# Layer norm of the convolution branch in three steps on three buffers, tail loads moved forward, a changed gate column order and a ring of four tiles for the last stores

**Profile.** One profiled execution on the slowest core, in us unless ns is written; L12 is line 12 of the kernel. 1 busy time (PEld: TensorE's weight loads), 2 busy tenths in 40 slices (PEclk: granted clock), 3 DMA queues, 4 the chain that ended last, 5 costly groups with the idle time before them and its releaser, 6 DMA issues.

```text
span 1747.1 us, 26751 instructions; the slowest of 8 cores (1725.8 to 1747.1 us)
## 1 busy us (share of the span) xinstructions
PE 1382.5 (79%) x7527; PEld 653.8 (37%) x7672; DVE 900.6 (52%) x1451; ACT 716.1 (41%) x1174; POOL 439.0 (25%) x526
## 2 busy tenths in 40 slices
PE   2766699969999998787999876679996468773895
PEld 1433344334434443342444333335552134441342
DVE  2544343245444334465675756745673267763643
ACT  3544254456644454464332325522234223334231
POOL 2311233523123432412334231200002000124022
PEclk9878899979999999898999998979997679996998
DMA  9255632573334112774435337698862677964666
GB/s 208 92 140 125 109 85 71 101 147 99 97 92 99 43 37 49 192 232 164 107 90 132 100 89 239 207 209 210 227 186 67 179 194 205 227 151 83 189 111 107
DMA packets 178206, 239.72 MB, mean 137 GB/s; under 512 B 23656, under 2 KB 137064, under 8 KB 177168
## 3 DMA queue, kind: packets, MB, share of 16 engines
q1 hardware_dynamic: 113760, 140.64, 26.1%
q0 software_dynamic: 18736, 51.21, 19.1%
q10 hardware_dynamic: 45568, 46.16, 9.8%
HBM read 186.60 MB, written 82.61 MB: 154 GB/s over the span
## 4 chain that ended last, share of the span: by engine, by line
PE 47%; DMA 15%; DVE 12%; issue 11%; ACT 6%; POOL 4%; ACTq 2%; SPq 1%; DVEq 1%; POOLq 0%
PE pR L924 13%; PE pR L1069 10%; DMA out<-prep 6%; PE pXY L1026 3%; PE pS L998 3%; DMA buf<-conv 3%; DMA buf<-g 2%; PE pR L1049 2%; PE pR L936 2%; DVE buf L652 2%; DMA poolw<-e_pool_w 2%; POOL lnt L1841 2%; PE pR L1151 2%; ACT snst L1336 1%; DMA buf<-prep 1%
## 5 line engine op out<-in xcount | busy, mean ns | idle before, releaser
L924 PE MATMUL pR<-hT,Wr 128*128 128x512 bf16 x1237 | 311.7, 399 | 35.6 <-ACT hT L1200 14.5
L1069 PE MATMUL pR<-hT,buf 128*128 128x512 bf16 x1097 | 273.0, 399 | 30.1 <-DVE t L1618 21.8
L1362 ACT ACTIVATE PTt<-pS,biasb 128x1024 bf16<-128x1024 f32 (+3 forms) x160 | 157.7, 985 | 146.0 <-PE pS L1003 92.4
L924 PEld LDWEIGHTS pR<-hT,Wr 128*128 128x128 bf16 x1280 | 123.7, 102 | 184.5 <-issue 70.8
L1069 PEld LDWEIGHTS pR<-hT,buf 128*128 128x128 bf16 x1120 | 111.3, 101 | 162.7 <-issue 59.8
L1049 PE MATMUL pR<-Wr 128*128 128x512 bf16 x435 | 109.7, 400 | 33.9 <-DVE prep L1569 30.6
L1218 ACT ACTIVATE tb<-pR 128x512 f32<-128x512 f32 x120 | 71.2, 595 | 141.0 <-PE pR L924 65.6
L1787 POOL TENSOR_TENSOR ost<-ost,half 128x1 f32<-128x1 f32 x64 | 36.4, 570 | 354.2 <-DVE ost L1573 325.4
L1751 POOL TENSOR_TENSOR ul<-ul 128x526 f32<-128x526 f32 (+3 forms) x80 | 88.9, 1112 | 128.0 <-ACT ul L1344 110.2
L1382 ACT ACTIVATE prep<-pR 128x512 bf16<-128x512 f32 x94 | 55.8, 593 | 127.7 <-PE pR L1049 98.1
L1026 PE MATMUL pXY<-PTt,buf 128*64 128x512 bf16 (+3 forms) x640 | 91.7, 365 | 13.6 <-ACT PTt L1362 13.1
(11 more groups left out here) (250 smaller groups left out, 2457.7 us busy)
## 6 DMA issues: line engine op xcount, KB each, us to landing
xb<-x SPq DMA_DIRECT2D x64, 512.0 KB, 5.1
out<-prep SPq DMA_DIRECT2D x32, 512.0 KB, 3.6
buf<-cs ACTq DMA_DIRECT2D x128, 128.0 KB, 4.8
out<-prep POOLq DMA_DIRECT2D x32, 512.0 KB, 5.8
Wr<-e_w POOLq DMA_DIRECT2D x40, 256.0 KB, 8.5
buf<-o_w POOLq DMA_DIRECT2D x40, 256.0 KB, 5.4
buf<-mat ACTq DMA_DIRECT2D x64, 160.0 KB, 4.5
buf<-conv ACTq DMA_DIRECT2D x64, 160.0 KB, 5.7
```

What stands on the lines that cost most here:

```text
L924: ins = e.matmul(rb(it), lhsT=w[:, q, :], rhs=hT[:, q, c * 512:(c + 1) * 512], start=(q == 0), stop=(q == 7))
L1069: ins = e.matmul(rb(it), lhsT=w1[n % 8][:, q, :], rhs=hT[:, q, c * 512:(c + 1) * 512], start=(q == 0), stop=(q == 7))
L1362: e.activation(out=PT[g % 2][:, :, off:512], in_=pS[:, :].rearrange("p (h t) -> p h t", h=2)[:, :, off:512], func=AF.Exp, scale=scale, bia ...
```

**Timings so far.**

- time, median of 3 runs: 1775.34 us (1759.20 to 1777.93)
- the profiled execution: time / span of its slowest core: 1749.3 us / 1747.1 us
- spans of the 8 cores in it: 1725.8 to 1747.1 us
- TensorE matmul busy: 1382.5 us, 79% of the span
- VectorE / ScalarE / GpSimd busy: 52% / 41% / 25%
- chain that ended last, by engine: TensorE 47%, DMA 15%, VectorE 12%, issue 11%, ScalarE 6%, GpSimd 4%
- TensorE waits for the load of `poolw` in 0 to 60 us: one wait of 9.9 us, ending at about 43 us
- busy tenths of TensorE in 40 slices of 43.7 us: 2766699969999998787999876679996468773895

**Task.**

```python
def conformer_conv(a, gl, dw, ln_g, ln_b, pw):
    g = a * jax.nn.sigmoid(gl)
    c = depthwise_conv(g, dw)                      # 31 taps, causal
    mu = jnp.mean(c, axis=-1, keepdims=True)       # over 512 channels
    var = jnp.mean(jnp.square(c - mu), axis=-1, keepdims=True)
    n = (c - mu) * lax.rsqrt(var + EPS) * ln_g + ln_b
    return jax.nn.silu(n) @ pw

def odd_mixer(h, ...):
    su, gc, ca, cb, gd = split(h @ w_in)
    y = s5_ssm(su, ...)
    ya, yb = split(y @ glu_w + glu_b)
    ssm_out = ya * jax.nn.sigmoid(yb) * jax.nn.silu(gc)
    conv_out = conformer_conv(ca, cb, dw, ln_g, ln_b, pw) * jax.nn.silu(gd)
    return concatenate([ssm_out, conv_out]) @ w_out

# both layers: h = rms_norm(x, pre_g); x = x + rms_norm(mixer(h), post_g)
# x is (16, 2048, 1024) float32
```

**Modification.**

- The layer norm's item is split in three, so that the three engines meet the piece at three places of the list: `ln` (GpSimd, the subtraction), `lm` (VectorE, the product) and `la` (ScalarE and the store). `lnt` becomes three buffers, and the subtraction of piece n waits for piece n-3 to be finished. The square root (`lsq`) and the reciprocal (`lrc`) become items of their own.
- The loads of the first three blocks of b = 1's groups stand right behind `lrc` of b = 0 and no longer behind the whole stage.
- For b = 1 the `gd` products run block by block of tokens (c outer), and the loads `yl` and `gl` of b = 0's tail stand behind single items of that stage. The `gl` loads of b = 1 stand among the outputs of b = 0.
- In phase 6 the groups of b = 1 are spread over the whole tail; before, the loads and the first four groups stood ahead of it.
- The output tiles of layer 1 go round four buffers (two `yv` and two `xb`); before, round two.
- At the start, the small load of `p32` is issued second and only the pooling products wait for the loads that end with `poolw`; the preparation items `s5` and `csb` stand later, and the ScalarE part of `csb` is an item `csa` of its own.

```diff
             L += [("cb", b, m, c), ("ca", b, m, c)]
-    L += [(k, b, m, c) for k in ("gc", "gd") for m in range(4) for c in range(4)]
+    L += [("gc", b, m, c) for m in range(4) for c in range(4)]
+    L += [("gd", b, m, c) for c in range(4) for m in range(4)] if b else [("gd", b, m, c) for m in range(4) for c in range(4)]
     return L
...
+def ln_items(b):
+
+    L = [("ln", b, 0), ("lsq", b), ("ln", b, 1), ("lrc", b), ("ln", b, 2), ("lm", b, 0)]
+    for q in range(8):
+        if q + 1 < 8:
+            L.append(("lm", b, q + 1))
+        L.append(("la", b, q))
+        if q + 3 < 8:
+            L.append(("ln", b, q + 3))
+    return L
+
+
 def tail_items(b):
-    L = [("gl", b, 0), ("gl", b, 1), ("snl", b, 0), ("snl", b, 1)]
+    L = []
     for c in range(4):
...
             L.append(("yl", b, c + 2))
-            L.append(("gl", b, c + 2))
     L += [("pw", b, m, 0) for m in range(4)] + [("snl", b, 2)]
...
         outs[k:k] = [("pw", b, m, c + 1) for m in range(4)] + ([("snl", b, c + 3)] if c == 0 else [])
+    if b == 0:
+        for c in range(3):
+            k = outs.index(("outn", 1, b, 4 * c + 6)) + 1
+            outs[k:k] = [("gl", 1, c)]
     return L + outs
...
     first = proj_items(0, True)
-    for it, new in ((("nrm", 0, 3), ("s5", 0)), (("rot", 0, 0), ("s5", 1)), (("qk", 0, 0, 3), ("s5", 2)), (("ga", 0, 0, 0), ("s5", 3)),
-                    (("gb", 0, 0, 1), ("s5", 4)), (("qk", 0, 1, 2), ("s5", 5)), (("qk", 0, 1, 3), ("s5", 6)), (("V", 0, 1, 0), ("csb", 0)),
-                    (("ga", 0, 1, 1), ("csb", 1)), (("qk", 0, 2, 2), ("csb", 2)), (("ga", 0, 2, 0), ("csb", 3))):
+    for it, new in ((("nrm", 0, 3), ("s5", 0)), (("rot", 0, 0), ("s5", 1)), (("V", 0, 0, 1), ("s5", 2)), (("gb", 0, 0, 1), ("s5", 3)),
+                    (("qk", 0, 1, 1), ("s5", 4)), (("qk", 0, 1, 3), ("s5", 5)), (("V", 0, 1, 0), ("s5", 6)), (("V", 0, 1, 1), ("csb", 0)),
+                    (("ga", 0, 1, 1), ("csa", 0)), (("gb", 0, 1, 0), ("csb", 1)), (("qk", 0, 2, 1), ("csa", 1)), (("qk", 0, 2, 3), ("csb", 2)),
+                    (("V", 0, 2, 1), ("csa", 2)), (("ga", 0, 2, 0), ("csb", 3)), (("gb", 0, 2, 0), ("csa", 3))):
         k = first.index(it) + 1
...
     sc += attention_items(3, out_items(0, 0) + weave(in1_items(0), setup, 0.92), 3)
-    lns = [[("ln", b, q) for q in range(8)] for b in range(2)]
     first = [[("ul", b, 0), ("ml", b, 0), ("ml", b, 1), ("ml", b, 2)] for b in range(2)]
     sc += [("phase", 5)] + first[0]
-    sc += out_items(0, 1) + spread(in1_items(1), ssm_items(0) + lns[0], 0.0, 0.92)
-    sc += first[1]
+    side = ssm_items(0) + ln_items(0)
+    k = side.index(("lrc", 0)) + 1
+    side[k:k] = first[1]
+    ins = spread(in1_items(1), side, 0.0, 0.92)
+    for it, new in ((("gd", 1, 1, 0), [("yl", 0, 0), ("yl", 0, 1)]), (("gd", 1, 1, 1), [("gl", 0, 0)]), (("gd", 1, 1, 2), [("gl", 0, 1)]),
+                    (("gd", 1, 1, 3), [("gl", 0, 2)])):
+        k = ins.index(it) + 1
+        ins[k:k] = new
+    sc += out_items(0, 1) + ins + [("gl", 0, 3), ("snl", 0, 0), ("snl", 0, 1)]
     sc += [("phase", 6)]
-    ssm = ssm_items(1)
-    k = ssm.index(("cv", 1, 3)) + 1
-    sc += [("yl", 0, 0), ("yl", 0, 1)] + tail_items(0)[:4] + ssm[:k]
-    sc += spread(tail_items(0)[4:], ssm[k:] + [("yl", 1, 0), ("yl", 1, 1)] + lns[1], 0.0, 0.9)
-    sc += [("phase", 7)]
+    sc += spread(tail_items(0), ssm_items(1) + [("yl", 1, 0), ("yl", 1, 1)] + ln_items(1), 0.0, 0.9)
+    sc += [("phase", 7), ("gl", 1, 3), ("snl", 1, 0), ("snl", 1, 1)]
     sc += tail_items(1)
...
         yv = [prep[:, 0:2048].bitcast(F32), prep[:, 2048:4096].bitcast(F32)]
+        yt = yv + [xb[0][:], xb[1][:]]
         r1 = rp[:, 0:1024].bitcast(F32)
...
         yst = [sbt(L1, f"yst{i}", [128, 2, 256], BF16) for i in range(2)]
-        lnt = sbt(L1, "lnt", [128, 4, 256], F32)
+        lnt0 = sbt(L1, "lnt0", [128, 4, 256], F32)
         snst = [sbt(L1, f"snst{i}", [128, 4, 256], BF16) for i in range(2)]
...
         mo = rp[:, :].rearrange("p (g n) -> p g n", g=4)
+        lnt = [t.rearrange("p (h k) -> p h k", h=4) for t in (lnt0[:].rearrange("p h k -> p (h k)"), rp[:, 0:2048].bitcast(F32), ul2[:, 0:1024])]
         ea = buf[1][:, :].bitcast(F32)
...
         y_st = [sem("y_st0"), sem("y_st1")]
-        y_ac = [sem("y_ac0"), sem("y_ac1")]
+        y_ac = [sem(f"y_ac{i}") for i in range(4)]
         e_ld, e_dv, e_act, e_st, e_pl = [sem(k) for k in ("e_ld", "e_dv", "e_act", "e_st", "e_pl")]
...
                                 e.dma_start(out=pow_d[:, :, n:n + 4].rearrange("c p x -> p c x"), in_=t.rearrange("p (c x) -> p c x", c=8)).then_inc(e_st, 16)
-                    elif k == "csb":
+                    elif k == "csa":
                         i = it[1]
...
                             stores_done(e, b, 16)
-                        made(e, ("gd", 1, 3, 3) if b == 0 else ("out", 1, 0, 4 * c + 3, 1))
+                        made(e, ("gd", 1, 3, c) if b == 0 else ("out", 1, 0, 4 * c + 3, 1))
                         e.dma_start(out=hT[:, :, c * 512:(c + 1) * 512], in_=gate_d[b, :, :, c * 512:(c + 1) * 512].rearrange("k p t -> p k t")).then_inc(gl_ld[c], 16)
...
                         if n < 2:
-                            made(e, ("gd", 1, 3, 3))
+                            made(e, ("gc", 1, 2 * n + 1, 3))
                         else:
...
                     e.wait_ge(y_st[i], 16 * 16)
-                    e.wait_ge(y_ac[i], 16 * 16)
+                for i in range(4):
+                    e.wait_ge(y_ac[i], 16 * 8)
...
             def _(e):
-                e.wait_ge(s_id, 16)
+                e.wait_ge(s_id, 32)
                 for it in SCHED:
                     k = it[0]
-                    if it == ("rot", 0, 0):
-                        e.wait_ge(s_cstp, 16 * 4)
+                    if it == ("pm", 0, 0, 0):
+                        e.wait_ge(s_cstp, 16 * 3)
                     if k == "tr":
...
                         e.activation(out=e_h, in_=e_h, func=AF.Sin, scale=-2 * math.pi, bias=half[:, 2:3]).then_inc(e_act, 1)
-                    elif k == "csb":
+                    elif k == "csa":
                         i = it[1]
...
                             e.activation(out=yst[n % 2][:], in_=ybank.rearrange("p (h k) -> p h k", h=2), func=AF.Copy).then_inc(y_out, 1)
-                    elif k == "lst":
+                    elif k == "lsq":
                         b = it[1]
                         e.activation(out=lrstd[:], in_=lvar[:], func=AF.Sqrt, bias=EPS).then_inc(l_sd, 1)
-                    elif k == "ln":
+                    elif k == "la":
                         b, q = it[1:]
...
                             g = 4 * q + h
-                            e.activation(out=snst[n % 2][:, h, :], in_=lnt[:, h, :], func=AF.Silu, scale=lngb[:, g:g + 1], bias=lngb[:, 32 + g:33 + g]).then_inc(l_act, 1)
+                            e.activation(out=snst[n % 2][:, h, :], in_=lnt[n % 3][:, h, :], func=AF.Silu, scale=lngb[:, g:g + 1], bias=lngb[:, 32 + g:33 + g]).then_inc(l_act, 1)
                     elif k == "pu":
...
                         col = 5 * (i % 32)
-                        y0, y1 = yv[tt % 2][:, 0:512], yv[tt % 2][:, 512:1024]
+                        y = yt[tt % 4] if l else yv[tt % 2]
+                        y0, y1 = y[:, 0:512], y[:, 512:1024]
                         o0, o1 = ("out", l, b, tt, 0), ("out", l, b, tt, 1)
-                        if i >= 2:
-                            e.wait_ge(y_st[i % 2], 16 * min(i // 2, 16))
-                            e.wait_ge(n1_hb, min(i - 1, 32))
-                        if i >= 34:
-                            e.wait_ge(y_ac[i % 2], 16 * ((i - 32) // 2))
+                        if 2 <= i < 34:
+                            e.wait_ge(y_st[i % 2], 16 * (i // 2))
+                            e.wait_ge(n1_hb, i - 1)
+                        if i >= 36:
+                            e.wait_ge(y_ac[i % 4], 16 * ((i - 32) // 4))
                         if l == 0:
...
                         e.tensor_tensor(out=lvar[:], in0=lbank[:, 256:512], in1=lvar[:], op=ALU.subtract).then_inc(l_dv, 1)
+                    elif k == "lrc":
+                        b = it[1]
                         e.wait_ge(l_sd, b + 1)
                         e.reciprocal(out=lrstd[:], in_=lrstd[:]).then_inc(l_dv, 1)
-                    elif k == "ln":
+                    elif k == "lm":
                         b, q = it[1:]
...
                         e.wait_ge(l_sub, n + 1)
-                        e.tensor_tensor(out=lnt[:], in0=lnt[:], in1=lrstd[:].unsqueeze(1).broadcast_to([128, 4, 256]), op=ALU.mult).then_inc(l_mul, 1)
+                        e.tensor_tensor(out=lnt[n % 3], in0=lnt[n % 3], in1=lrstd[:].unsqueeze(1).broadcast_to([128, 4, 256]), op=ALU.mult).then_inc(l_mul, 1)
                     elif k == "ya":
...
                 e.dma_start(out=identb[:], in_=cd["ident"][:, :]).then_inc(s_id, 16)
+                e.dma_start(out=p32[:], in_=cd["p32"][:, :]).then_inc(s_id, 16)
```

(17 more changed lines are left out.)

**Outcome.** The edit saved 3.9% of the run time.

The changed kernel took 1687.5 us (median of 4 executions, 1682.41 to 1747.62) beside 1767.27 us before (4 executions, 1750.63 to 1777.93). The ratio of comparable executions is 0.9613, 95% interval 0.9585 to 0.9641: 3.9% faster, about 68 us.

What follows compares the result with a forecast made beforehand. No engine was taken as full; the bound was the chain of waits, chiefly norm pieces through one buffer. Terms of 56, 12, 8 and 4 us sum to 80; 62 were taken, giving 1713 us, between 1675 and 1755.

Steps and rivals of the forecast that it cites:

- A piece should cost about 2.3 us, eight pieces 19 us, 56 us for both norms: Both layer norms: with three buffers a piece costs its longest step, eight take 19 us not 47, saving 56 us together.
- The early loads, 12 us more: Behind the first norm: group loads before its pieces and tail loads one stage earlier cut TensorE's 21.9 us wait; 12 us.
- the strongest other side: Norm items and row 1's groups meet in queues, early loads delay weights: about 1785 us; within 1% 0.07, slower 0.02.
- The last tail, 8 us, from four buffers for the output tiles: Last tail: four buffers take the 6.87 us accumulating store off the chain until TensorE's 3.5 us a tile binds; 8 us.
- The wait for the pool weights leaves the first products, worth 4 us, since other loads are waited for then: Start: the 9.9 us wait goes, worth 4 us, as the projection stage then waits for other loads and vector engines.
- the discount: Whole sum: 62 of 80 us taken, for TensorE's lower clock, evenly spread groups filling freed time, and concurrent DMAs slowing each other.

**Why the prediction was right in direction and range, and where its sum was wrong.**

**The main cause of the measured gain** (ratio 0.9613, about 68 us) is that the layer norm's pieces no longer pass one after another through one buffer. With the one buffer and the old order of its items put back and all else as changed, the stretch from the first group of b = 0 to the last gated product of b = 1 grew from 455.8 to 483.2 us, 27.4 us, and the ratio was 0.9783. With three buffers but the old order of the items it was 458.1 us, 25.1 us less than with one buffer on the same chip, so it is mostly the buffers and not the staging. The second cause is the placement of the loads and groups: put back alone it costs 14.6 us in the same stretch, ratio 0.9734. The two overlap: each alone, reckoned from the kernel before (503.6 us), gives 33.2 us (the norm) and 20.4 us (the placement), 53.6 together, where the two at once give 47.8. The ring of four adds 4 us and the start 4 to 6 (3.9 and 5.9 us in two comparisons). Together (47.8 + 4 + 5.9) that is about 58 us, against 54 in the median span of the cores and 61.6 in that of the slowest core. These lengths come from traces on several chips and carry about 3 us each.

**"A piece should cost about 2.3 us, eight pieces 19 us, 56 us for both norms": the mechanism was right, the size was not. This is the term that failed.** One piece's SiLU began 5.9 us after the last one's in the kernel before; now it is 3.8 us in the first norm and 3.1 in the second (medians of the cores), so eight pieces take about 30 and 25 us and not 19. Besides, 10.0 and 9.0 us pass between a norm's first subtraction and its first SiLU (6.6 and 7.5 before), for the square root, the reciprocal and the first product, a part that was left out of the sum. From the first subtraction to the last SiLU the norms went from 49.9 and 50.8 us to 38.4 and 32.9, together 29 us less, and the norm's change was worth 27 us to the kernel (33 where the placement was old), not 56. A piece was sized by its longest step, as if the three engines met nothing but each other's results. Four things stood in the way, all in the traces:

- GpSimd and VectorE held each other up. In the groups of the kernel before, where one waits for the other, VectorE's product takes 1224 ns on average; in the changed one up to 1900:

```profile
L1671 DVE TENSOR_TENSOR lnt<-lnt,lrstd 128x1024 f32<-128x1024 f32 x16 | 19.6, 1224 | 36.5 <-POOL lnt L1841 36.5
```

```profile
L1697 DVE TENSOR_TENSOR ul<-ul,lrstd 128x1024 f32<-128x1024 f32 x5 | 9.5, 1900 | 3.9 <-POOL ul L1869 3.7 <-DVE lrstd L1691 0.2
L1697 DVE TENSOR_TENSOR lnt<-lnt,lrstd 128x1024 f32<-128x1024 f32 x6 | 9.2, 1531 | 1.3 <-POOL lnt L1869 1.1 <-DVE lrstd L1691 0.2
L1697 DVE TENSOR_TENSOR rp<-rp,lrstd 128x1024 f32<-128x1024 f32 x5 | 8.0, 1605 | 1.5 <-POOL rp L1869 1.5
```

 If the two can't overlap at all, a piece costs 2.14 + 1.24 = 3.4 us and not 2.3, eight of them 27 us: an estimate from the durations before, and one that could have been made then, had the overlap been doubted. In fact three of the eight subtractions are done before the first product, which leaves 5 x 2.14 + 8 x 1.24 = 20.6 us for seven steps from piece to piece, 2.9 us each, again an estimate; 2.9 us was measured in the first norm with the old placement.
- The results had two buffers only, and the stores had become slower where loads run beside them. Their median from issue to landing in 1300 to 1400 us (the lines of the kernel before, of the changed one and of the one with the old placement):

```profile
sn<-snst SPq DMA_DIRECT2D x8, 256.0 KB, 2.3
...
sn<-snst SPq DMA_DIRECT2D x8, 256.0 KB, 5.2
...
sn<-snst SPq DMA_DIRECT2D x8, 256.0 KB, 2.5
```

 With one norm buffer and the early loads they took 2.6 us: there the norm is spread over 53 us and meets less of the loads. With three norm buffers, the early loads and four result buffers the first norm took 32.2 us, and the stretch from the first group of b = 0 to the last projection was 6.5 us shorter (207.5 against 214.0); the second norm didn't change.
- The loads that were moved ahead of the pieces are issued from ScalarE's queue. Its waits in the first norm of the changed kernel (1314 to 1354 us) show these stores and these issues:

```profile
ACT snst L1359 <- DMA sn<-snst: 7.7, 2, 4.6
ACT tb L1241 <- issue: 4.9, 1, 4.9
```

- The evictions of TensorE's results stand between the pieces, as the list is spread. One piece's four SiLU parts take 2.06 us and an eviction 0.58, so with one eviction between them ScalarE's pieces begin 2.44 us apart where nothing else holds them, already more than 2.3:

```profile
1336.56 2.06 ACT L1359 ACTIVATE snst<-lnt,lngb 128x256 bf16<-128x256 f32 x4
1338.52 0.58 ACT L1241 ACTIVATE tb<-pR 128x512 f32<-128x512 f32 x1
1339.00 2.06 ACT L1359 ACTIVATE snst<-rp,lngb 128x256 bf16<-128x256 f32 x4
```

 What the evictions alone cost wasn't measured.

**"The early loads, 12 us more": too low, and with a price that was named only as the strongest other side.** The gap between the last projection and the first gated product was 27.7 us and is 0.2. Part is given back: the groups that used to fill the gap now run in the stages beside it, and the first norm is 38.4 us long with the early loads and 31.1 without. Net 14.6 us. So a small form of the counter-case, early loads and pieces meeting in the queues, did happen, about 7 us of it; four result buffers took back 6 of the 7, so most of it was the wait for the slower stores.

**"The last tail, 8 us, from four buffers for the output tiles": right in kind, twice too large.** With two buffers for these tiles the kernel lost 1.0 us up to the last output product and 3.1 us behind it. TensorE's own pace already held most of that stage (72.5 us before, 70.3 after), so the store could free little there.

**"The wait for the pool weights leaves the first products, worth 4 us, since other loads are waited for then": the size right (3.9 and 5.9), the place only in part.** The 9.9 us wait of the first rotation gave way to one of 10.4 us for ScalarE, which waits for a tile of `x`, another load as was said. The first rotation began 0.9 us earlier (44.7 to 43.8), and with the start put back, on another chip, it began 2.5 us later. The rest, 3.0 and 3.4 us, comes after it and before the first attention product, where the preparation items were moved, on which the prediction set no term; which item does it wasn't tried. That both together make about the 4 us forecast is in part luck.

**"The sum is 80, I take 62": the discount was needed**, since the terms as measured make 27 + 15 + 4 + 6, about 52, and 58 with the overlap counted. Of its reasons one is seen: transfers that now run together do slow each other, as the stores above. The others weren't tried, and that a lump of 18 us came near the 22 between 80 and 58 is in part luck. The predicted 1713 us lay 25 us above the measured 1687.5. Most of that is the starting point: the 62 us were taken from the median of 1775.34, while the ratio of comparable executions puts the kernel before at 1687.5 / 0.9613 = 1755 us, 20 us less. As a ratio, 1713 / 1775.34 = 0.965 was forecast and 0.961 measured.

**What to carry to other kernels.**

A chain of pieces through one buffer shows in the chain of waits as a repeating pattern; its period less the pace after the change is the gain, but that pace is not the longest step: add the steps of engines that hold each other up, look for the next ring (here the buffers of the stores), ask what will run beside its transfers, and look at what is issued from the same queues. When a wait is taken away, read what the waiting instruction's own input waits for at the same moment: here another wait ended within about a microsecond of it. And price a closed gap by the stages on both sides of it, since the work that filled it goes there.

**What the runs showed of the hardware.**

VectorE and GpSimd excluded each other, and not in proportion to the work. With both inputs in SBUF, VectorE's 128x1024 product took 1.22 us alone and up to 3.15 us beside GpSimd's subtraction; GpSimd's subtraction took 2.13 us alone and up to 3.1 us beside the product; and a step on one element per partition took 2.09 us instead of 0.15, to the end of the subtraction that was running. VectorE's eviction with one input in PSUM, begun 0.14 us into a subtraction, took its usual 0.75 us. The Trainium skill, "SBUF — State Buffer", section "Who interferes with whom", states that a VectorE instruction with two SBUF inputs contends with a GpSimd instruction that reads SBUF, by an exclusive lock. By the same section, a VectorE instruction with at most one SBUF input, outside the modes that use two ports, doesn't contend. This case's traces agree, by the numbers above.

A store slows down where other transfers run beside it. The norm's 256 KB stores took 2.3 us in the kernel before (median of eight) and 5.2 in the changed one; in 1300 to 1350 us the DMA engines were busy for 0.20 of the time before and for 0.56 after.
